# Reordering the first stage of an encoder layer: scale before shift, forget units on unshifted rows

### What does this kernel compute?

```python
mod = c_act @ w_ada[layer] + b_ada[layer]
shift1, scale1, gate1, shift2, scale2, gate2 = [m[:, None, :] for m in jnp.split(mod, N_MOD, axis=-1)]
h = _layernorm(x) * (1.0 + scale1) + shift1
mix = _token_mixer(h, w_in[layer], rel_bias[layer], attn_norm_g[layer],
                   lower_bounds[layer], gnorm_g[layer], w_o[layer])
...
# in the mixer: proj = h @ w_in, split into q, k, v (attention) and q_b, f_b, i_b, g_b (recurrence)
f = lb + (1.0 - lb) * jax.nn.sigmoid(f_logit.astype(jnp.float32))
log_f = jnp.log(f)
k = 1.0 - f
# S_t = diag(f_t) S_{t-1} + k_t i_t^T, o_t = S_t^T q_t
```

### Which lines change?

The scale blocks 4 to 7 are loaded and multiplied first, each into a PSUM bank of its own. The transposed rows of tiles 0 to 3 are first copied back over the row buffers, then scaled into hT[0]; tiles 4 to 7 are scaled as they leave PSUM. All 16 F units of the history run on rows without shift, and their results are kept raw in eight float32 tiles. The shift blocks 0 to 3 come after; their part in the F units is 8 columns of matmuls of the forget weights with the shift (the FB event), given to the tanh as its bias, and the shift is added in place to hT[0] and hT[1]. Then all 32 I units follow, then K, V and Q. All engines get new orders, row tiles 8 to 15 and their buffers are moved, and the loads of block 8 and of the next group's K, Q and V weights wait for other events than before. Not shown in the diff: the buffers' addresses, further lines of the ScalarE and VectorE orders, and the rest of the TensorE order, which goes on with K, V and Q units in turn with the transposes of tiles 10 to 15 and of head groups 2 and 3.

```diff
     three, two = (0, 1, 2), (0, 1)
-    for gr in range(4):
-        put(three, [("F", gr, 0, 0), ("F", gr, 0, 1)] + [("I", gr, T) for T in range(4)])
-        put(three, [("F", gr, 1, 0), ("F", gr, 1, 1)] + [("I", gr, T) for T in range(4, 8)])
-    put(three, [("K", 0, 1, 0), ("K", 0, 1, 1), ("K", 0, 2, 0), ("K", 0, 2, 1)] + [("V", 0, T) for T in range(4, 12)])
-    put(three, [("Q", 0, 0, 0), ("Q", 0, 0, 1), ("K", 0, 3, 0), ("K", 0, 3, 1)] + [("V", 0, T) for T in range(12, 16)])
-    put(three, [("Q", 0, 1, 0), ("Q", 0, 1, 1)])
+    for tg in range(2):
+        put(three, [("F", gr, tg, hh) for gr in range(4) for hh in range(2)])
+    put(three, [("I", gr, T) for gr in range(4) for T in range(8)])
+    put(three, [("K", 0, 1, 0), ("K", 0, 1, 1)] + [("V", 0, T) for T in range(4, 8)])
+    put(three, [("K", 0, 2, 0), ("K", 0, 2, 1)] + [("V", 0, T) for T in range(8, 12)])
+    put(three, [("Q", 0, 0, 0), ("Q", 0, 0, 1)] + [("V", 0, T) for T in range(12, 16)])
+    put(three, [("K", 0, 3, 0), ("K", 0, 3, 1), ("Q", 0, 1, 0), ("Q", 0, 1, 1)])
...
-    ADA_SLOT = {i: (i + 1) % 3 for i in range(8)}
-
-    def ada_slot(nb):
-        return ADA_SLOT[nb] if nb < 8 else (1 if nb == 15 else 2)
+    ADA_FIRST = {4: adaX, 5: adaH, 6: slot16[2], 7: adaW, 0: slot16[2], 1: adaO[0], 2: adaO[1], 3: adaO[0]}
 
     def ada_place(nb):
 
-        return (adaX, adaX_in) if nb >= 20 else (slot16[ada_slot(nb)], w16_in[ada_slot(nb)])
+        if nb < 8:
+            return ADA_FIRST[nb], ada0_in[nb % 4]
+        return (adaX, adaX_in) if nb >= 20 else (slot16[1 if nb == 15 else 2], w16_in[1 if nb == 15 else 2])
+
+    FIRST_BANK = {4: 0, 5: 1, 6: 2, 7: 7, 0: 7, 1: 7, 2: 7, 3: 7}
...
         def load_ada(nb):
-            if 3 <= nb < 8:
-                after("A", nb - 3)
+            if nb == 0:
+                after("A", 6)
+            elif nb in (1, 2):
+                g.wait_ge(a_h.h, a_h.at("scale", 12))
+                g.wait_ge(v_h.h, v_h.at("scale", 15))
+            elif nb == 3:
+                after("A", 1)
             elif nb == 8:
-                after("I", 2, 7)
+                g.wait_ge(v_ln.h, v_ln.at("b", 15))
             elif nb == 15:
                 after("V", 3, 15)
             elif nb == 20:
                 g.wait_ge(v_h2.h, v_h2.at("d", 5))
-            elif nb >= 9:
...
+                after("FB")
             load(w8_in[0], slot8[0], w_in, C_K + ga, "k", ga)
 
         def load_q(ga):
-            after(*(("Q", ga - 1, 1, 1) if ga > 0 else ("I", 0, 7)))
+            if ga == 0:
+                g.wait_ge(v_nk.h, v_nk.at("h", 1, 1))
+                load(q0_in, q0w, w_in, C_Q, 0)
+                return
+            if ga == 1:
+                g.wait_ge(pe_ds.h, pe_ds.at("h", 3, 1))
...
-        for nb in range(8):
-            load_ada(nb)
+        load_ada(4)
+        load_ada(5)
+        load_ada(6)
         load_hf(0)
+        load_ada(7)
+        load_hf(1)
+        load_hf(2)
+        load_hf(3)
+        load_ada(0)
+        load_ada(1)
+        load_ada(2)
+        load_ada(3)
         load_hi(0)
-        load_hf(1)
         load_hi(1)
-        load_hf(2)
+        load_k(0)
         load_hi(2)
-        load_k(0)
+        load_v(0)
+        load_hi(3)
         load_q(0)
-        load_hf(3)
-        load_hi(3)
         load_ada(8)
-        load_v(0)
         load_k(1)
+        load_q(1)
         load_v(1)
-        load_q(1)
         load_ada(9)
         load_k(2)
...
-        once(v_mod, "sc1")
-        pe_tr.inc(pe.transpose(ps[7][0:32, 128:256], modfm[:, 0:32], ident_f[:]), "mod1")
-        for T in range(4):
-            x_tr(T)
+        first_ada(4)
+        x_tr(0)
+        x_tr(1)
+        first_ada(5)
+        x_tr(2)
+        x_tr(3)
+        first_ada(6)
+        first_ada(7)
         for gr in range(4):
             unit("F", gr, 0, 0)
             unit("F", gr, 0, 1)
-            if gr > 0:
-                k_tr(gr - 1, 0)
-            unit("I", gr, 0)
-            unit("I", gr, 1)
-            if gr == 0:
-                x_tr(4)
-            else:
-                k_ds(gr - 1, 0)
-            unit("I", gr, 2)
-            if gr == 0:
-                x_tr(5)
-            unit("I", gr, 3)
-            if gr == 0:
-                x_tr(6)
-                x_tr(7)
-            else:
-                k_tr(gr - 1, 1)
-            unit("F", gr, 1, 0)
-            unit("F", gr, 1, 1)
-            if gr > 0:
-                k_ds(gr - 1, 1)
-            unit("I", gr, 4)
-            unit("I", gr, 5)
-            if gr > 0:
-                ln_tr(6 + 2 * gr)
-            unit("I", gr, 6)
-            unit("I", gr, 7)
-            if gr > 0:
-                ln_tr(7 + 2 * gr)
-
+        for T in range(4, 8):
+            x_tr(T)
+        first_ada(0)
+        unit("F", 0, 1, 0)
+        unit("F", 0, 1, 1)
+        unit("F", 1, 1, 0)
+        unit("F", 1, 1, 1)
+        first_ada(1)
+        unit("F", 2, 1, 0)
+        unit("F", 2, 1, 1)
+        unit("F", 3, 1, 0)
+        unit("F", 3, 1, 1)
+        first_ada(2)
+        first_ada(3)
+
+        once(v_mod, "shb")
+        for gr in range(4):
+            for hh in range(2):
+                col = 32 + 2 * gr + hh
+                for kc in range(16):
+                    mm = pe.matmul(ps[7][:, col:col + 1], slot8[gr][:, kc, hh * 128:(hh + 1) * 128], shb[:, kc:kc + 1], start=kc == 0, stop=kc == 15)
+        pe_unit.inc(mm, "FB")
+        pe_tr.inc(pe.transpose(ps[6][0:32, 0:128], modfm[:, 0:32], ident_f[:]), "mod1")
+
+        for T in range(8):
+            unit("I", 0, T)
+        for T in range(6):
+            unit("I", 1, T)
+        k_tr(0, 0)
+        unit("I", 1, 6)
+        unit("I", 1, 7)
+        k_tr(0, 1)
+        k_ds(0, 0)
+        unit("I", 2, 0)
+        unit("I", 2, 1)
+        k_ds(0, 1)
+        unit("I", 2, 2)
+        k_tr(1, 0)
+        unit("I", 2, 3)
+        unit("I", 2, 4)
+        k_tr(1, 1)
+        k_ds(1, 0)
+        unit("I", 2, 5)
+        unit("I", 2, 6)
+        k_ds(1, 1)
+        unit("I", 2, 7)
+        ln_tr(8)
+        for T in range(4):
+            unit("I", 3, T)
+        ln_tr(9)
+        for T in range(4, 8):
+            unit("I", 3, T)
         unit("K", 0, 1, 0)
         unit("K", 0, 1, 1)
...
+        def scale_chunk(c):
+            a.wait_ge(v_mod.h, v_mod.at("sc", 4 + c // 4))
+            if c == 0:
+                a.wait_ge(a_h.h, a_h.at("x", 3, 2))
+                a.wait_ge(v_h.h, v_h.at("x", 3, 3))
+            a_h.inc(act(hT[0][:, c, :].rearrange("p (t n) -> p t n", t=4), xfm[:, :, c * 128:(c + 1) * 128], AF.Identity, scale=modfm[:, 16 + c:17 + c]), "scale", c)
...
+        def h_raw(gr, tg):
+            bank = unit("F", gr, tg, 0)
+            a_ev.inc(act(hth[gr][tg][:, 0, :], bank, AF.Copy), "F", gr, tg, 0)
+
+        def h_tanh(gr):
+            for tg in range(2):
+                for hh in range(2):
+                    src = a_ev if hh == 0 else v_ev
+                    a.wait_ge(src.h, src.at("F", gr, tg, hh))
+                    a_gate.inc(act(hth[gr][tg][:, hh, :], hth[gr][tg][:, hh, :], AF.Tanh, scale=0.5, bias=fb[:, 2 * gr + hh:2 * gr + hh + 1]), "tanh", gr, tg, hh)
...
+        a.wait_ge(v_mod.h, v_mod.at("fb"))
+        tables_silu()
+        h_tanh(0)
+        a.wait_ge(pe_tr.h, pe_tr.at("mod1"))
+        a_mod.inc(act(modT[0:32, :], ps[6][0:32, 0:128], AF.Copy), "T1")
+        for gr in range(1, 4):
+            h_i(0, 2 * gr - 2)
+            h_i(0, 2 * gr - 1)
+            h_tanh(gr)
+        tables_exp()
+        h_ln(0, 0)
+        h_ln(0, 1)
+        h_i(0, 6)
+        h_i(0, 7)
+        h_i(1, 0)
+        h_exp(0, 0)
+        h_i(1, 1)
+        h_i(1, 2)
+        h_exp(0, 1)
+        h_i(1, 3)
+        h_i(1, 4)
...
+        def scale_ready(nb):
+            v.wait_ge(pe_unit.h, pe_unit.at("A", nb))
+            cols = slice(4 * nb, 4 * nb + 4)
+            v_mod.inc(v.scalar_tensor_tensor(out=modfm[:, cols], in0=ps[FIRST_BANK[nb]][:, cols], scalar=1.0, in1=bada[:, cols], op0=ALU.add, op1=ALU.add), "sc", nb)
+            v.wait_ge(v_mod.h, v_mod.at("sc", nb))
+            for c in range(4 * nb - 15, 4 * nb - 12):
+                v_h.inc(v.tensor_scalar(out=hT[0][:, c, :].rearrange("p (t n) -> p t n", t=4), in0=xfm[:, :, c * 128:(c + 1) * 128],
+                                         scalar1=modfm[:, 16 + c:17 + c], scalar2=None, op0=ALU.mult), "scale", c)
+
+        def shift_ready(nb):
+            v.wait_ge(pe_unit.h, pe_unit.at("A", nb))
+            cols = slice(4 * nb, 4 * nb + 4)
+            v_mod.inc(v.tensor_tensor(out=modfm[:, cols], in0=ps[7][:, cols], in1=bada[:, cols], op=ALU.add), "sh", nb)
+            v.wait_ge(v_mod.h, v_mod.at("sh", nb))
+
+        def shift_add(nb, tg):
+            for c in range(4 * nb, 4 * nb + 4):
+                ins = v.tensor_scalar(out=hT[tg][:, c, :], in0=hT[tg][:, c, :], scalar1=modfm[:, c:c + 1], scalar2=None, op0=ALU.add)
+            return ins
...
-        v.wait_ge(pe_unit.h, pe_unit.at("A", 7))
```

(288 more changed lines are left out.)

192 lines of the change are left out of this document (77 added, 115 removed).

### What did one profiled run look like?

The page is one execution under the profiler, slowest core; times in us unless marked ns, Lnnn a source line. Parts: engine busy times, 40 slices in busy tenths (PEclk is TensorE's granted clock), DMA queues, the critical chain, the costliest instruction groups (busy, mean ns, idle before and its releaser), DMA issues.

```text
span 2011.7 us, 33040 instructions; the slowest of 8 cores (1999.1 to 2011.7 us)
## 1 busy us (share of the span) xinstructions
PE 1828.0 (91%) x12356; PEld 975.3 (48%) x12356; DVE 849.4 (42%) x1431; ACT 606.6 (30%) x1264; POOL 170.7 (8%) x330
## 2 busy tenths in 40 slices
PE   0148999999999979998998999999999999999997
PEld 0135666475665546664444444444444444444443
DVE  2036654788888825555598201000001000033068
ACT  2036461566666635664236200000000000000000
POOL 2100000001010011100010110100000000000000
PEclk9998999999999989998998999999999999999999
DMA  9999453466755276648886396665434444775676
GB/s 195 170 211 221 98 105 76 73 121 101 137 84 87 43 126 106 102 77 181 230 171 156 64 149 108 107 110 100 93 67 71 84 84 90 161 162 113 123 189 209
DMA packets 67420, 249.40 MB, mean 124 GB/s; under 512 B 8032, under 2 KB 8512, under 8 KB 61888
## 3 DMA queue, kind: packets, MB, share of 16 engines
q0 software_dynamic: 46080, 167.79, 51.6%
q1 hardware_dynamic: 21184, 79.50, 12.1%
HBM read 391.91 MB, written 23.12 MB: 206 GB/s over the span
## 4 chain that ended last, share of the span: by engine, by line
PE 79%; DMA 9%; DVE 4%; issue 3%; ACT 3%; POOL 1%; DVEq 0%; ACTq 0%; SPq 0%; POOLq 0%
PE pp_S L1234 15%; PE pp_ps L1234 15%; PE pp_ps L778 9%; PE pp_ps L774 9%; PE pp_H L1249 6%; PE pp_S L1249 6%; DMA sb_slot<-w_ada 5%; PE pp_ps L1249 4%; PE pp_H L956 2%; PE pp_S L774 2%; PE pp_S L778 2%; PE pp_S L940 2%; PE pp_ps L1145 2%; DMA sb_adaR<-w_adam 1%; DMA sb_xb<-xs 1%
## 5 line engine op out<-in xcount | busy, mean ns | idle before, releaser
L1234 PE MATMUL pp_S<-sb_h2T,sb_half 128*128 128x512 bf16 x1408 | 313.9, 381 | 6.6 <-ACT sb_h2T L1293 6.6
L1234 PE MATMUL pp_ps<-sb_h2T,sb_half 128*128 128x512 bf16 x1408 | 311.0, 379 | 0.0
L774 PE MATMUL pp_ps<-sb_hT,sb_half 128*128 128x512 bf16 x1104 | 258.3, 386 | 6.4 <-DVE sb_hT L1753 4.6
L1234 PEld LDWEIGHTS pp_S<-sb_h2T,sb_half 128*128 128x128 bf16 x1408 | 137.7, 98 | 172.6 <-issue 10.8
L1234 PEld LDWEIGHTS pp_ps<-sb_h2T,sb_half 128*128 128x128 bf16 x1408 | 137.0, 98 | 163.8
L774 PEld LDWEIGHTS pp_ps<-sb_hT,sb_half 128*128 128x128 bf16 x1104 | 105.7, 99 | 124.3 <-issue 16.1
L778 PE MATMUL pp_ps<-sb_half,sb_hT 128*128 128x256 bf16 x1344 | 159.7, 273 | 0.8 <-ACT sb_hth L1293 0.8
L2139 DVE TENSOR_TENSOR sb_actT<-sb_sgb,pp_S 128x512 bf16<-128x512 f32 x44 | 30.2, 687 | 261.7 <-PE pp_S L1234 254.5
L2139 DVE TENSOR_TENSOR sb_actT<-sb_sgb,pp_ps 128x512 bf16<-128x512 f32 x44 | 30.2, 687 | 261.6 <-PE pp_ps L1234 261.6
L778 PEld LDWEIGHTS pp_ps<-sb_half,sb_hT 128*128 128x128 bf16 x1344 | 128.2, 98 | 15.3 <-issue 1.0
L1249 PE MATMUL pp_H<-sb_ringE,sb_actT 128*128 128x512 bf16 x528 | 129.5, 379 | 0.0
(11 more groups left out here) (209 smaller groups left out, 2266.8 us busy)
## 6 DMA issues: line engine op xcount, KB each, us to landing
sb_half<-w_f POOLq DMA_DIRECT2D x88, 512.0 KB, 11.9
sb_slot<-w_ada POOLq DMA_DIRECT2D x64, 512.0 KB, 15.6
sb_half<-w_in POOLq DMA_DIRECT2D x64, 512.0 KB, 13.9
sb_ringE<-w_f POOLq DMA_DIRECT2D x44, 512.0 KB, 7.6
sb_xb<-xs SPq DMA_DIRECT2D x16, 1024.0 KB, 16.1
sb_slot<-w_o POOLq DMA_DIRECT2D x20, 512.0 KB, 12.4
sb_adaR<-w_adam POOLq DMA_DIRECT2D x16, 512.0 KB, 8.5
sb_x1p<-xs SPq DMA_DIRECT2D x8, 1024.0 KB, 16.2
```

Source lines behind the costliest of these rows:

```text
L774: mm = pe.matmul(bank, w[:, kc, c0:c0 + 128], hT[tg][:, kc, :], start=kc == 0, stop=kc == 15)
L1234: mm = pe.matmul(ps[b_ + part], slot8[2 * i + part][:, kc, c0:c0 + 128], h2T[:, kc, th_ * 512:(th_ + 1) * 512], start=kc == 0, stop=kc == 15)
```

### How fast was the old version?

| | before |
|---|---|
| time, median of 3 runs | 2088.82 us (2012.74 to 2164.1) |
| the profiled execution's own time | 2013.27 us |
| its span on the slowest core | 2011.7 us |
| spans of the 8 cores | 1999.1 to 2011.7 us |
| PE / DVE / ACT busy | 91% / 42% / 30% |
| mean granted TensorE clock of that core | 0.981 |

### What happened to the run time?

The edit hardly moved the run time (-0.28%).

| | before | changed |
|---|---|---|
| time, median | 2012.93 us (9 runs) | 2007.88 us (9 runs) |
| ratio | 1 | 0.9972, 95% interval 0.9962 to 0.9982 |
| span of the profiled execution, slowest core | 2011.7 us | 2004.3 us |
| median of the eight cores' spans | 2006.6 us | 2002.9 us |
| mean granted clock of that core | 0.981 | 0.962 |

What follows compares the result with a forecast made beforehand. Weight transfers were taken to bound the kernel's start, TensorE the rest. First value unit at 167 us, 131 us of work and 10 us allowance end the stage 48 us earlier; less 2 to 4 us, 2013 becomes 1968 us, range 1942 to 2000.

Steps and rivals of the forecast that it cites:

- 55 us of forget units: First 160 us, bound by weight transfers: all 16 forget units run there, at 6.91 us a pair, 55 us.
- projections began around 160 us: Kernel before: second four x tiles load until 153.4 us, projections begin around 160 us, then TensorE nearly full to 355.8 us.
- The first value unit would start at 167 us: History's value units wait for eight adaLN blocks, forget weights and x; then last matvecs, shift additions and bias: 167 us.
- The 153 us for the bytes: Before the first value unit: some 29.5 MB must be moved, which the kernel before had done by 153 us.
- The shift additions, put at some 3 us: Between the last adaLN block and the first value unit: adding the shift takes some 3 us.
- 131 us of work: TensorE from first value unit to stage end: units 111.5 us, row transposes 9.2, state 10; together 131 us.
- 10 us for waits and a lower clock: Same stretch: allowance of 10 us on top of TensorE's work; the stage ends near 308 us instead of 356.
- 105 were forecast: VectorE from first value unit to stage end: about 105 us of work, 80% busy in order, few long waits.
- Late weights would give back 2 to 4 us: Start of attention: block 8 and next key weights wait for the last row tile, some 16 us before; need about 18.
- The rest would move as it is: After the start of attention: the rest is TensorE-bound and moves earlier unchanged.

### Why was the prediction wrong?

The forecast was 1968 us (1942 to 2000), 45 us faster; 2007.88 us were measured, 0.28% faster. Of the 45 us 40 are missing. The main cause, for half of them shown by runs: the new hand-written orders and buffer waits kept TensorE waiting where it had work. With three such places changed and nothing else (the orders ahead of the value units, the orders from them on, and the load of the next heads' key weights), the kernel took 1985.2 us, a ratio of 0.987 instead of 0.997, which is 20 us.

- **TensorE would do 55 us of forget units while the transfers run.** The mechanism was right. The units ran at 81 to 119 us and 142 to 171 us, ahead of the shift, and the stage ended 15.5 us earlier (340.5 instead of 356.0 us, median of the cores), although its value units start 34 us later (181.5 instead of 147.9 us). The prediction also said that projections began around 160 us in the kernel before. They began at 139 us there; no term of its sum used this.
- **The first value unit would start at 167 us, when the transfers have moved 29.5 MB by 153 us.** This step failed first. It started at 183 us on the profiled core. The 153 us for the bytes was a floor, and I took it for the limit. The path that ended last was scale block 7 (78 us), forget units on tiles 0 to 3 (until 119 us, with 4.4 us of waiting for the last forget weights), statistics and transposes of tiles 4 to 7 (until 141 us), forget units on these (until 171 us), then shift and bias. The shift additions, put at some 3 us, took 7.6 us of it. The path passed through one copy on VectorE that stood ahead of three tiles' statistics. Beside it, the load of shift block 3 went out only at 158.2 us, behind matvecs that waited in TensorE's order while the DMA engines were idle, and landed 1.2 us before it was needed. With the order ahead of the value units changed and nothing else, value units started at 168.5 us, and the kernel took 1995.9 us, a ratio of 0.992. That this is close to the 167 us of the forecast is in part luck: even there the path ran over TensorE and VectorE, and the weights of the first value units had landed 4 us before them.
- **131 us of work and 10 us for waits and a lower clock.** The work was sized right: 9.3 us of row transposes against 9.2, value units of 1.75 us. The allowance was too small: the stage from 183 to 341.4 us took 158 us, 17 more than forecast. TensorE idled 20 us between 200 and 325 us, in pieces of 5.1, 4.7 and 3.9 us and smaller ones. VectorE had 100 us of work in the stage, where 105 were forecast. But it was idle when work was missing (17.1 us from 183 us on), so that it was 78% busy between 200 and 325 us and late when others needed it. With two row tiles loaded earlier, statistics moved into that gap and steps of ScalarE swapped, the first scores came 7 us earlier and the kernel took 2000.3 us, a ratio of 0.9946.
- **The lower clock was part of that.** A pair of 512-column units takes 6.91 us at the full clock, but 9.80 us after the wait for scale block 7, 9.46 us after the wait of 4.4 us for forget weights and 8.99 us after the wait of 5.1 us at 269 us; in the 25 us from 275 us on the granted clock was 0.80, a mix of its two levels, 1.2 and 2.4 GHz. So each of these gaps cost its own length and 2 to 3 us more. This agrees with the Trainium skill, "TensorE: Matmul & The Clock Gate", Part 1, which has it that "the default state is throttled, and activity releases the throttle". I did not run a kernel that holds the clock up, so this share is read from rows and not tested alone.
- **Late weights would give back 2 to 4 us.** Mis-sized. I counted the load only from the last row tile on and missed that the key weights of the next group of heads also wait until the last key unit of the first group has left their slot; the new order moved that unit from the seventh-last of the stage to the third-last. They were issued at 333.9 us, behind 2 MB of adaLN block 8, and TensorE stood 9.3 us, and then took 6.09 us for a unit of 3.45. Of 15.5 us gained, 6.7 were left. With that load early the first key unit came at 340.0 instead of 350.1 us; the kernel took 2003.1 us (0.9957, an interval that overlaps the changed kernel's), as part of the gain turned into a wait of 5.3 us for the bias table.
- **The rest would move as it is.** Nearly right: the 6.7 us at the first key unit of the next group are 4.7 at the last scores, 4.3 at the first FFN matmul and 3.7 at the end.

With all three places changed, 17 us are still missing to the forecast, and no run shows their cause; what follows is read from the trace. By the cores' medians 4 us of them are the start (171.5 against 167) and some 10 the rest of the first stage, where TensorE still waits in pieces of up to 4 us. The remaining 3 go in the attention stage and were not traced down.

### What carries over to other kernels?

Bytes divided by the rate give the earliest possible time and no forecast: before using it, look up in each queue what every load waits for and behind what that event stands in its own engine's order. When units are reordered, check for each later load which unit frees its buffer and where that unit now stands. Two engines that are each some 80% busy in written-out orders (TensorE 84% and VectorE 78% here, from 200 to 325 us) don't interleave for nothing; walk them with the arrival times. Charge a gap in TensorE's work by the rows of the kernel at hand: gaps of 4 to 9 us cost 2 to 3 us more than their length here.

### What did the runs show of the hardware?

VectorE took its instructions in the written order, even where the next ones had all their data: it stood 10.4 us for one copy, with two loaded tiles behind it at first and three from 110 us on. That agrees with the Trainium skill, "PSUM — Partial Sum Buffer", section "Engine vs sequencer instructions", which calls these queues strict FIFO. GpSimd's load queue behaved alike: it stood 72.2 us, until 158.2 us, for one event. The loads that it had issued before kept the DMA engines busy until 146.7 us, and then they ran dry, down to 6 GB/s.

The mean granted clock was 0.962 on the profiled core against 0.981, although TensorE had more to do early. The whole difference lies ahead of 341 us (0.86 against 0.96; 0.98 in both kernels from there on), and not all of it cost time: from 40 to 80 us the row reads 0.59 in the changed kernel and 1.00 in the kernel before, and TensorE mostly waited in both. Why the row reads 1.00 over the first 120 us of the kernel before, where TensorE did little but wait, no run here explains. What cost time are the slow units behind the waits: in the stage from 183 to 341 us the clock was 0.92, against 0.96 between 160 and 356 us in the kernel before.
